# Out products of tile 17 ahead of the first product of the Fourier gate

### What is the reference?

```python
# layer 0, end
y = jnp.concatenate([y_a, y_b], axis=-1) * jax.nn.silu(z)
x = x + gate * (y @ w_out)
xc = xc + cgate * (yc @ w_out)
# layer 1, start
h = rms_norm(x, norm_g) * (1 + scale) + shift
u = h @ w_in
f = u[..., :C_WIDTH]
z = u[..., CD_Z_OFF:]
...
y_c = fourier_mix(f, w_fourier)
y = jnp.concatenate([y_c, y_d], axis=-1) * jax.nn.silu(z)
```

### What was edited?

In TensorE's program, the first product of the Fourier gate is put behind the transposes of tile 14 and the out products of tile 17, directly ahead of the second product of the gate. No other engine's program is changed.

```diff
         turn(13)
         project(16)
-        four_zproj(pe, 0)
         turn(14)
         project(17)
+        four_zproj(pe, 0)
         four_zproj(pe, 1)
         turn(15)
         four_zproj(pe, 2)
```

### What did one profiled run look like?

One profiled execution on the slowest core, in us unless ns is written; L12 is line 12 of the kernel. 1 busy time (PEld: TensorE's weight loads), 2 busy tenths in 40 slices (PEclk: granted clock), 3 DMA queues, 4 the chain that ended last, 5 costly groups with the idle time before them and its releaser, 6 DMA issues.

```text
span 1055.3 us, 20327 instructions; the slowest of 8 cores (1039.6 to 1055.3 us)
## 1 busy us (share of the span) xinstructions
PE 956.2 (91%) x6821; PEld 393.6 (37%) x6821; DVE 593.3 (56%) x1019; ACT 708.6 (67%) x950; POOL 91.0 (9%) x156
## 2 busy tenths in 40 slices
PE   4878898889899998999999999999999999998996
PEld 1334444443233332333344455444343333333333
DVE  3448787752544345243576677473526756565667
ACT  3138665679899998999968676712223868687543
POOL 7022110000000000000001011200110010000112
PEclk9989999989999999999999999999999999999999
DMA  9995743394112021242043335243645440211256
GB/s 176 157 204 92 151 80 62 57 141 100 42 26 60 18 65 25 54 81 62 22 138 122 120 121 161 56 125 30 98 84 138 161 61 9 63 41 61 79 164 236
DMA packets 62402, 98.68 MB, mean 94 GB/s; under 512 B 17719, under 2 KB 41783, under 8 KB 61789
## 3 DMA queue, kind: packets, MB, share of 16 engines
q0 software_dynamic: 38688, 30.61, 21.0%
q1 hardware_dynamic: 23614, 66.77, 20.0%
HBM read 99.33 MB, written 18.91 MB: 112 GB/s over the span
## 4 chain that ended last, share of the span: by engine, by line
PE 66%; ACT 13%; DVE 8%; issue 7%; DMA 4%; another core or an unknown queue 1%; POOL 0%; ACTq 0%; DVEq 0%; POOLq 0%
PE PS L1803 8%; PE PS L878 6%; ACT ARENA L951 6%; PE PS L1709 5%; PE PS L893 5%; DMA YT<-w_ada 4%; PE PS L1135 4%; PE PS L1118 4%; PE PS L905 3%; PE PS L1780 3%; PE PS L1815 3%; PE PS L1449 3%; PE PS L1835 3%; PE PS L922 3%; PE PS L661 2%
## 5 line engine op out<-in xcount | busy, mean ns | idle before, releaser
L951 ACT ACTIVATE ARENA<-PS 128x1024 bf16<-128x1024 f32 x292 | 274.0, 1048 | 13.3 <-PE PS L878 11.8
L878 PE MATMUL PS<-ARENA 64*128 64x512 bf16 x576 | 114.9, 392 | 12.0 <-ACT ARENA L951 8.2
L1803 PE MATMUL PS<-HT,W 128*128 128x512 bf16 (+1 forms) x416 | 95.4, 376 | 1.3 <-DVE ARENA L1720 1.2
L893 PE MATMUL PS<-ARENA 128*64 128x512 bf16 x584 | 93.6, 401 | 0.2 <-ACT ARENA L951 0.2
L1897 ACT ACTIVATE ARENA<-PS 128x1024 bf16<-128x1024 f32 (+1 forms) x68 | 65.3, 984 | 33.6 <-PE PS L1815 33.5
L878 PEld LDWEIGHTS PS<-ARENA 64*128 64x128 bf16 x576 | 31.8, 93 | 121.5 <-issue 121.5
L988 DVE TENSOR_SCALAR YT<-PS,VT 128x512 bf16<-128x512 f32 (+1 forms) x20 | 13.9, 696 | 101.0 <-PE PS L922 101.0
L1135 PE MATMUL PS<-ARENA,YT 128*128 128x512 bf16 x288 | 68.0, 391 | 0.2 <-issue 0.2
L1118 PE MATMUL PS<-HT,W 128*128 128x512 bf16 (+1 forms) x320 | 65.0, 358 | 0.0
L1709 PE MATMUL PS<-W,YT 128*128 128x512 bf16 x256 | 57.1, 379 | 4.5 <-DVE YT L1951 4.5
L905 PE MATMUL PS<-ARENA 128*32 128x256 bf16 x1168 | 59.6, 281 | 0.8 <-DVE ARENA L979 0.8
(11 more groups left out here) (237 smaller groups left out, 1636.8 us busy)
## 6 DMA issues: line engine op xcount, KB each, us to landing
YT<-w_ada POOLq DMA_DIRECT2D x12, 1024.0 KB, 11.3
XTB<-x SPq DMA_DIRECT2D x16, 512.0 KB, 5.0
xs<-ARENA SPq DMA_DIRECT2D x16, 512.0 KB, 2.9
ARENA<-xs SPq DMA_DIRECT2D x12, 512.0 KB, 5.0
out<-ARENA SPq DMA_DIRECT2D x12, 512.0 KB, 2.9
ARENA<-ARENA SPq DMA_DIRECT2D x64, 82.7 KB, 2.1
ARENA<-x SPq DMA_DIRECT2D x10, 512.0 KB, 4.5
ARENA<-ARENA SPq DMA_DIRECT2D x64, 65.8 KB, 2.0
```

Source lines behind the costliest of these rows:

```text
L878: m = pe.matmul(to, k, QT[64 * h:64 * (h + 1), p, b * 512:(b + 1) * 512], start=True, stop=True)
L893: pe.matmul(bank(4 + u % 2)[64 * h:64 * (h + 1), :], VA0[:, kt, 128 * h:128 * h + 64], PTs[n % NPT][:, h, :], start=first, stop=last)
L951: act.activation(PTs[n % NPT], PSt[n % 2][:, :].rearrange("p (a n) -> p a n", a=2), AF.Exp, scale=0.125).then_inc(at_e, 1)
L1803: m = pe.matmul(bank(6 + f % 2)[:, 0:tn], Wn[:, k, w0:w0 + 128], HT[:, k, t0:t0 + tn], start=(k == 0), stop=(k == KC - 1))
```

### What were the times without the change?

| | before |
|---|---|
| time, median of 3 runs | 1054.75 us (1053.83 to 1055.77) |
| the profiled execution: its time, span of its slowest core | 1056.86 us, 1055.3 us |
| spans of the 8 cores | 1039.6 to 1055.3 us |
| TensorE matmuls busy | 956.2 us (91%) |
| ScalarE busy | 708.6 us (67%) |
| VectorE busy | 593.3 us (56%) |
| the chain that ended last, TensorE | 66% |
| the chain that ended last, ScalarE | 13% |

### Did it help?

New time over old: 1.0047, so close to no change.

The changed kernel takes 1060.08 us (median of 12 runs) against 1055.68 us for the kernel before in runs made beside it. The ratio is 1.0047, with a 95% interval of 1.0024 to 1.0070: the change makes the kernel about 0.5% slower. (The ratio leaves out runs in which one die was clocked lower, so it is not the quotient of the two medians; without those runs the medians are 1058.53 and 1054.34 us.) That is the direction of the forecast, but the time of 1060.08 us lies above the range of 1055.9 to 1058.6 us.

A forecast was written before the change was run, and what follows sets the result against it. Around the change TensorE was taken to alternate between its own work and waits for ScalarE. The sum was 1054.75 + 2.6 (the slip of tile 16's transposes), about 1057.3 us, range 1055.9 to 1058.6 us.

The forecast's parts named there:

- The transposes of tile 14 stay where they are, with about 2.3 us of idle time ahead of them: Ahead of tile 14's transposes: ScalarE's write into HT stays, so they start near 663.55 and TensorE idles about 2.3 us.
- ScalarE's fixed order holds back the scaling of tile 15 and the square of tile 16, and the transposes of tile 16 slip by 2.6 us: ScalarE's write releasing tile 16's transposes: scaling, square and second SiLU follow the first SiLU, 1.04 + 1.04 + 0.5 = 2.6 us later.
- From there to layer 1 about the same 5.1 us: From tile 16's transposes to layer 1's first product: order unchanged, so about the same 5.1 us as before.
- The out products of tile 17 keep their place, and so cost what they cost before: TensorE behind tile 14's transposes: tile 17's out products do not move, its residual comes no earlier; no time added.
- Little slack takes the shift up: From layer 1 on: 24.29 us of products in one piece, then mostly TensorE's work, so little of the shift is absorbed.

### Why was the prediction right in direction and too small?

**The main cause.** The moved gate product had filled a wait of TensorE and had also fed ScalarE in time. Moved behind tile 17's out products, it costs twice before layer 1 can start: 2.39 us on all eight cores, of which 1.98 us come from ScalarE's fixed order, and 1.69 us more, on five of eight cores, from TensorE running about half of tile 17's out products at the half clock (1.2 instead of 2.4 GHz) after an idle time of 2.14 us. Together that is 4.08 us, from 15.98 to 20.06 us between tile 14's transposes and layer 1's first product; 4.08 / 1055.68 is 0.39%, inside the measured 0.24 to 0.70%. With eight matmuls whose result nobody reads put into TensorE's idle time the stretch took 18.42 us on all eight cores; with only ScalarE's order changed, so that its first two SiLUs come later, 16.39 us at the full clock; with both it took 16.44 us, and the kernel came to 1.0006 of the kernel before (0.9990 to 1.0023). Averaged over all eight cores of every execution counted, the changed kernel ran 3.7 us longer than the kernel before on a second chip, and with both mended 0.5 us longer, each within about 0.9 us.

**The transposes of tile 14 stay where they are, with about 2.3 us of idle time ahead of them.** Right: they still wait for the same write of ScalarE, now after 2.14 us instead of 0.38 us.

**ScalarE's fixed order holds back the scaling of tile 15 and the square of tile 16, and the transposes of tile 16 slip by 2.6 us.** Right in mechanism, and 0.2 us too large: they come 13.29 us behind tile 14's at the full clock, where before it was 10.91 us, 2.38 us later. Most of the 0.2 us is where ScalarE's wait ends: its first SiLU began 5.99 us behind tile 14's transposes (core 1), where the forecast used the second SiLU's 6.16 us (669.71 - 663.55) of the kernel before. With nothing changed but ScalarE's two SiLUs, moved behind that scaling and that square, the distance fell to 11.32 us. The Trainium skill says on this in "TensorE: Matmul & The Clock Gate", section "Architectural detail: the array is 16× 32×32, not 1× 128×128", that ScalarE's queue is strictly first in, first out. The trace agrees: the scaling of tile 15 had its last input at 657.6 us and began at 667.17, behind the SiLU.

**From there to layer 1 about the same 5.1 us.** Right: 5.07 us before (679.53 - 674.46), 5.08 after (679.05 - 673.97).

**The out products of tile 17 keep their place, and so cost what they cost before.** This step failed: the sum has no term for the half clock. Their place was right, their length was not: 5.14 instead of 3.46 us on five of eight cores, with the granted clock at 0.86 from 656 to 668 us on core 4. The forecast took TensorE's new idle time as a gap that costs nothing because something else sets its end. When eight matmuls whose result nobody reads were put into it, the half clock was gone from all eight cores and 1.6 us with it (20.06 to 18.42 us). The kernel before had a warning: on core 4 it idles for 2.42 us ahead of the transposes at 640.50, and the out products right behind it take 5.14 us; on its other seven cores the same idle time cost nothing. Since the time of a run is that of the slowest of eight cores, a penalty which falls on most of them belongs in the likeliest case, and the range, from 1055.9 to 1058.6 us, had no room for it. With the term the forecast would have been 1054.75 + 2.6 + 1.7 = 1059.0 us. The rest of the way to 1060.08 us is mostly the kernel before, which took 1055.68 us beside the changed one and not 1054.75: 1055.68 + 4.08 = 1059.76 us. From that base the forecast's own 2.6 us would have given 1058.3 us, inside the range, so the whole time alone would hardly show the missing term; the distances within each core do.

The Trainium skill gives the rate in "TensorE: Matmul & The Clock Gate", section "Wait — 56ns, not 53.3ns?": at the half clock, matmuls of 512 columns start 426.7 ns apart. The trace agrees: the weight loads of the slow products start 0.43 us apart (660.56 and 660.99).

**Little slack takes the shift up.** Right for the products right behind the change: layer 1's first long piece is 24.29 us before and after, and where no further half clock falls, layer 1 to the end takes the same (core 5 before 1044.8 - 670.44 = 374.4 us, core 7 after 1054.8 - 680.52 = 374.3).

**What stays open.** The whole-kernel ratios are wide beside the effect: 1.0047 (1.0024 to 1.0070) on one chip, 1.0024 (1.0006 to 1.0043) on another. The stretch around the change explains 0.39%. Half-clock stretches later in the kernel come on top: in the one profile on the first chip, three of eight cores of the changed kernel took 377.3 to 378.0 us from layer 1 to the end, where the kernel before took 374.2 to 375.8 us on its eight. Whether the change brings them or chance does, the runs do not tell. Nor do whole times show what either part gives back alone: with only the idle time filled the ratio was 1.0040, with only ScalarE's order changed 1.0044.

### What carries over to other kernels?

A wait of TensorE of some 2 us is not free just because another engine sets its end: the products behind it may run at half speed, here at a cost of 1.7 us on five of eight cores, so price a new hole by the gap and by the work right behind it, and look in the old trace for a hole of that size. Before moving a product, read the fixed order of the engine that consumes it, and ask which unrelated work waits behind that consumption. When the effect is a few us in a thousand, compare a distance between two events within each core: here it repeated to a few hundredths of a us where whole times scattered by several us.

### What did the runs show of the hardware that was not expected?

An idle time of TensorE (a hole) of 2.1 us was enough for the half clock. Over 24 cores in the three profiles that have the hole (the changed kernel twice, and once with only ScalarE's order changed) the half clock followed on 5, 6 and 7 cores. The other 6 had run at the half clock some 23 us earlier, behind the hole of about 2.4 us that all kernels have (granted clock 0.89 from 632 to 648 us). That hole of 2.4 us was followed by the half clock on 7 of all 48 cores, these 6 and one of the kernel before. In the 24 cores of the three profiles without the hole ahead of tile 14 (the kernel before, the changed one with eight matmuls put into the hole, and the same with ScalarE's order changed too) it never fell on tile 17. That one of two near holes meets it, but not both, was only seen, not tested.

The half clock can also turn up far from an edit. In the two kernels with only one of the two parts mended, it fell on all eight cores on a product at the start of the neighbourhood stage, on two of eight in the kernel before, and on none there in the first profile after. Core 7 of the kernel with only the hole filled has in its windows (granted clock 0.94 from 790 to 820 us) and its timeline:

```profile
790.00:820.00 30.00, 27.30 (x144) 10.58 (x142) 19.16 (x32) 11.08 (x13) 0.00 (x0) 0.94 0.46 120
```

```profile
803.76 3.23 PE L1810 MATMUL PS<-HT,W 128*128 128x512 bf16 x8
...
807.81 1.90 PE L1810 MATMUL PS<-HT,W 128*128 128x512 bf16 x8
```

and core 7 of the changed kernel, in its timeline, the same product at full speed:

```profile
806.60 1.90 PE L1803 MATMUL PS<-HT,W 128*128 128x512 bf16 x8
```

The product takes 3.23 instead of 1.90 us, and the rest of the kernel about 1.5 us more. It fits that those two kernels are as slow as the changed one although each has one part of the loss mended: averaged over all cores and executions they ran about 1.2 us longer than the stretch around the change accounts for. That is not shown beyond the fit, since each kernel has one profile, and the profile of the kernel with both parts mended has a later half-clock stretch on four of eight cores (377.5 to 378.1 us from layer 1 to the end) and is yet as fast as the kernel before. Why the half clock falls where it does in this stage was not tried.
